# Six buffers of a streaming transformer kernel allocated at other places in SBUF

### What does this kernel compute?

```
for li in range(2):                                   # first block
    x = x + 0.5 * swiglu(rmsnorm(x), ffn_w_in, ffn_w_out)
    x = x + (hgrn2_mixer if li == 0 else mla_mixer)(rmsnorm(x))
    x = x + 0.5 * swiglu(rmsnorm(x), ffn_w_in, ffn_w_out)
    x = x + sigmoid(rmsnorm(x) @ ple_w_gate) * (p @ ple_w_in)
x = rmsnorm(x, final_norm)
for layer in range(2):                                # second block
    x = x + (even_mixer if layer == 0 else odd_mixer)(rms_norm(x))
    x = x + conv_ffn(rms_norm(x), ffn_w_up, conv_w, conv_b, ffn_w_down)
```

### What does the change do?

Six allocations are made at another point of the list, behind `zero` and ahead of `eps`. No instruction is added, removed or moved on any engine, and each reads and writes the same tensors as before.

```diff
         x = sb("x", [P, KD, SEQ])
-        x_hi = sb("x_hi", [P, KD, SEQ], F32R)
-        x_lo = sb("x_lo", [P, KD, SEQ], F32R)
         par = sb("par", [P, N_PARAMS])
...
         zero = sb("zero", [P, 512], F32R)
+        x_hi = sb("x_hi", [P, KD, SEQ], F32R)
+        x_lo = sb("x_lo", [P, KD, SEQ], F32R)
+        c_hi = sb("c_hi", [P, 2, SEQ], F32R)
+        c_lo = sb("c_lo", [P, 2, SEQ], F32R)
+        q_both = sb("q_both", [P, KD, SEQ], F32R)
+        x_lo_2 = sb("x_lo_2", [P, KD, SEQ], F32R)
         eps = sb("eps", [P, 1])
         work = sb("work", [P, 10880])
         small = sb("small", [P, 64])
         lat = tmp[:, 0:4, :]
-        c_hi = sb("c_hi", [P, 2, SEQ], F32R)
-        c_lo = sb("c_lo", [P, 2, SEQ], F32R)
-        q_both = sb("q_both", [P, KD, SEQ], F32R)
         q_hi, q_lo = q_both[:, 0:4, :], q_both[:, 4:8, :]
-        x_lo_2 = sb("x_lo_2", [P, KD, SEQ], F32R)
```

### What does the profiler show before the change?

The page is one execution under the profiler, slowest core; times in us unless marked ns, Lnnn a source line. Parts: engine busy times, 40 slices in busy tenths (PEclk is TensorE's granted clock), DMA queues, the critical chain, the costliest instruction groups (busy, mean ns, idle before and its releaser), DMA issues.

```text
span 1875.0 us, 36715 instructions
## 1 busy us (share of the span) xinstructions
PE 1796.4 (96%) x14496; PEld 1765.3 (94%) x14496; DVE 1212.7 (65%) x1764; ACT 960.3 (51%) x1091; POOL 356.2 (19%) x280
## 2 busy tenths in 40 slices
PE   7999999989999999997998999989899999999999
PEld 7999999979999899996998999988799999989998
DVE  6555689975555665555666655565487776567776
ACT  5444677674444744443333534475365555555453
POOL 2000400020005500034565000366500011020001
PEclk9999999999999999998999999999899999999999
DMA  5556323335554455533343455443344553344452
GB/s 214 217 184 232 125 102 112 131 109 195 185 187 163 152 183 187 190 123 108 118 126 132 180 179 182 181 142 132 127 156 166 182 188 138 128 160 179 179 199 92
DMA packets 45169, 298.25 MB, mean 159 GB/s; under 512 B 5025, under 2 KB 5409, under 8 KB 15921
## 3 DMA queue, kind: packets, MB, share of 16 engines
q1 hardware_dynamic: 45104, 297.38, 44.6%
HBM read 296.31 MB, written 1.05 MB: 159 GB/s over the span
## 4 chain that ended last, share of the span: by engine, by line
PE 79%; DVE 11%; ACT 5%; issue 3%; DMA 1%; POOL 0%; SPq 0%; ACTq 0%; DVEq 0%
PE wk L371 15%; PE wk L373 15%; PE wk L372 15%; PE acc L371 9%; PE acc L373 8%; PE acc L372 8%; DVE x_lo L448 2%; DVE sumsq L669 1%; PE wk L382 1%; PE wk L381 1%; PE wk L383 1%; PE wk L1023 1%; DVE x L413 1%; ACT w_hi L317 1%; ACT tmp L610 1%
## 5 line engine op out<-in xcount | busy, mean ns | idle before, releaser
L317 ACT ACTIVATE w_hi<-raw 128x2048 fp32r<-128x2048 f32 (+5 forms) x300 | 532.5, 1783 | 433.7 <-PE wk L373 361.7
L372 PE MATMUL wk<-x_lo,w_hi 128*128 128x256 f32 x2560 | 726.0, 284 | 0.0
L371 PE MATMUL wk<-x_hi,w_hi 128*128 128x256 f32 x2208 | 631.6, 286 | 16.6 <-DVE x_lo L448 13.0
L2532 POOL TENSOR_TENSOR w_lo<-raw,w_hi 128x512 fp32r<-128x512 f32 (+1 forms) x274 | 355.5, 1331 | 1503.8 <-ACT w_hi L317 1503.8
L373 PE MATMUL wk<-x_hi,w_lo 128*128 128x256 f32 x2208 | 626.4, 284 | 0.0
L343 DVE TENSOR_TENSOR w_lo<-raw,w_hi 128x2048 fp32r<-128x2048 f32 (+2 forms) x218 | 484.1, 2222 | 169.6 <-ACT w_hi L317 169.6
L372 PEld LDWEIGHTS wk<-x_lo,w_hi 128*128 128x128 f32 x2560 | 491.8, 192 | 0.6
L371 PEld LDWEIGHTS wk<-x_hi,w_hi 128*128 128x128 f32 x2208 | 425.2, 193 | 20.0 <-DVE x_lo L448 14.4
L373 PEld LDWEIGHTS wk<-x_hi,w_lo 128*128 128x128 f32 x2208 | 424.9, 192 | 0.0
L371 PE MATMUL acc<-h_hi,w_hi 128*128 128x256 f32 x1376 | 393.4, 286 | 18.6 <-DVE h_lo L2121 4.8
L372 PE MATMUL acc<-h_lo,w_hi 128*128 128x256 f32 x1376 | 388.7, 283 | 0.0
(11 more groups left out here) (312 smaller groups left out, 2184.4 us busy)
## 6 DMA issues: line engine op xcount, KB each, us to landing
raw<-w_ffn_loop SPq DMA_DIRECT2D x120, 1024.0 KB, 4.8
raw<-w_conv_loop SPq DMA_DIRECT2D x60, 1024.0 KB, 4.8
raw<-w_mla_loop SPq DMA_DIRECT2D x18, 768.0 KB, 4.2
raw<-w_hgrn_loop SPq DMA_DIRECT2D x10, 896.0 KB, 4.5
raw<-w_ple_gate SPq DMA_DIRECT2D x8, 1024.0 KB, 4.8
raw<-w_odd_loop SPq DMA_DIRECT2D x10, 768.0 KB, 4.2
raw<-w_even_loop SPq DMA_DIRECT2D x6, 1024.0 KB, 4.8
raw<-w_odd_proj SPq DMA_DIRECT2D x6, 1024.0 KB, 4.8
```

Of the source, the lines that this page charges most:

```text
L317: nc.scalar.activation(w_hi[slot][:, 0:n], raw[slot][:, 0:n], ACT.Copy).then_inc(S("hi_ready"), 1)
L371: nc.tensor.matmul(dst, hi, a_hi, start=start, stop=False, skip_group_check=True)
L372: nc.tensor.matmul(dst, hi, a_lo, start=False, stop=False, skip_group_check=True)
L2532: last = nc.gpsimd.tensor_tensor(w_lo[slot][:, a:b], raw[slot][:, a:b], w_hi[slot][:, a:b].bitcast(F32), ALU.subtract)
```

### How fast was the old version?

| | us |
|---|---|
| median of 3 runs | 1878.69 |
| the three runs | 1873.72, 1878.69, 1879.76 |
| the profiled execution, its own time | 1876.79 |
| its span, first to last instruction | 1875.0 |
| TensorE (PE) busy in it | 1796.4 |
| VectorE (DVE) busy | 1212.7 |
| ScalarE (ACT) busy | 960.3 |
| GpSimd (POOL) busy | 356.2 |

### What happened to the run time?

Run time went down by 0.87%.

The changed kernel ran in 1858.88 us (median of five runs, 1854.48 to 1861.51) against 1876.26 (1873.72 to 1879.76) for the kernel before on the same chip: a ratio of 0.9913, 95% interval 0.9894 to 0.9932. It is faster by 17.4 us, where 15.4 were forecast. The profiled execution took 1861.51, 1.8 more than its span.

A forecast was written before the change was run, and what follows sets the result against it. TensorE, busy for 96% of the span, was taken to bound the kernel. Gains of 12.1 us (feed-forward loops), 2.9 (rest) and 0.4 (token tiles) sum to 15.4, taking 1876.79 to 1861 us, range 1832 to 1876.

The forecast's parts named there:

- The bound: Whole kernel: TensorE, busy 96% of the span, sets the time by matmul count times the distance between two starts.
- The loops: Feed-forward loops, six parts of ten bodies of 96: 5760 matmuls gain 2.1 ns each, 12.1 us.
- The rest: Openings, latents, gates and mixers: 1370 of 2784 matmuls counted at 2.1 ns each, a gain of 2.9 us.
- The token tiles: Token tiles of 256 columns with x: 384 matmuls from 119.8 towards 117.9 ns, half reaching the end, 0.4 us.
- Writes at nothing: ScalarE's and VectorE's writes into the moved buffers, and their readings, keep their durations; the change in cost was put at nothing.
- No change: Matmul cadence: the two streams have own ports and order makes 120 against 117.9 ns; 1877 us, chance 0.14.
- Slower: Moved buffers' matmuls: only long gaps, say 125 ns, cost 36 us more, 1912 us; chance 0.06.
- Lower still: Matmuls fall to 113.3 ns: 7130 of them gain 47.8 us, 1829 us, or 1816 with h's; chance 0.17.
- The inference under it: TensorE's streamed and loaded addresses hinder each other by their difference over multiples of 128: 120.0 against 117.9 ns.

The follow-up runs named there:

- h at 128: Changed kernel with 64 unused bytes ahead of h_hi and 64 ahead of tmp: h at difference 128, x, q and c at 192; 1842.21 us, ratio 0.9816.

### Why was the prediction right?

**The bound.** TensorE's cadence set the time: its busy time fell and the span with it, and no engine or transfer became late.

**The loops, 12.1 us forecast.** x's 96 took 11.31 us where 11.3 were forecast, the body 16.96 where 16.97 were. Sixty bodies at 0.22 us less are 13.2 us. It is a little more than 12.1 because 120.0 became 117.8 and not 117.9. Not all of it is seen in the profiled execution: the first body of `ffn2` began there with a stretch at half clock, which before had ended ahead of that body (below).

**The rest, 2.9 us forecast.** The experiments split the gain by buffer instead: 9.8 us for x and 2.6 for the second pair and the latents. By the forecast's 2.1 ns the ten bodies of `ffn2` are 2.0 of those 2.6, and the other five parts 10.1, so openings, gates and latents gave little or nothing that these medians can tell, and 2.9 was if anything too much. Against the medians of the first comparison (17.4 less 13.2) it would be 4.2 with the token tiles. The two don't differ by more than their intervals.

**The token tiles, 0.4 us forecast.** This term was mis-sized. The matmuls of 256 columns went not to 117.9 but, in eight of eleven runs, to between 113.4 and 115.0 ns (a few waits of over 200 ns left out): the faster pace that h had shown in the earlier trace rows, which the forecast kept as a bound. In the odd layer's last four runs that is 192 x 6 ns = 1.2 us. The period may be the reason: here the weights are streamed and x is loaded, so that streamed less loaded is -64. Over 128 that is 64, h's place; over 256 it is 192, where the fast pace was seen most. No run separates this from a draw between two paces.

**Writes at nothing.** Right: 500 and 498 ns as before.

**The rivals.** "No change" (the streams have ports of their own and order makes the cadence) is out: h in its own order slowed to 120.0 when only the difference changed. "Slower" did not come at 64; that such a place exists is shown by 208 with its 123.3. "Lower still" came for token tiles and not for the loops: at 64 all 54 bodies with x stayed at 117.8. By the Trainium skill, page SBUF — State Buffer, section SBUF: two separate sides, TensorE's weight loads read through a port of their own and it waits for no one at SBUF. The trace does not agree, as far as cadences tell: moving the weights against the activations by 64 bytes made 118.7 to 120.0 of 117.8 ns.

**The inference under it.** That two streams hinder each other by how their addresses lie holds as far as the relation goes. The period taken for it, 128 bytes, was wrong, and made no difference in the loops only because the change gave x the same remainder over 1024 as h, so that every period that divides 1024 put x where h already was. What happens inside, collisions or something else, no run shows.

### What carries over to other kernels?

Where TensorE is full, divide starts by counts and compare the cadences of matmuls of one shape: 120.0 against 117.9 ns was 0.9% of this kernel, and changing nothing but the order of allocations won it. What counted was the activation's address less the weights', over multiples of 256 bytes: 0, 96 and 128 were slow, 64 steady in all loops, 192 with h at 128 best (ratio 0.9816). Try such layouts by running them several times, since some have two paces and the fastest one seen (113.3 ns in one loop) need not be what the next loop gets.

### What did the runs show of the hardware that was not expected?

- *A cadence by address difference.* Loop bodies, ns per matmul, two values where two paces were seen: 0: 120.0. 32: 116.7. 64: 117.8 (113.3 for some runs of h outside the loops, four runs of 48 in the kernel before). 96: 120.0, uneven. 128: 120.0 or 118.7 in one kernel, 119.0 in another. 160: 117.4 or 118.7. 192: 113.3 or 117.8 (to 114.0 behind another difference). 208: 117.8, 118.3 or 123.3. 224: 118.3. Where token tiles stream the weights, the list fits best with the sign turned: c at 96 gave 117.3, as 160 does, and c at 32 gave 118.1 to 118.5, as 224 does. x at 64 mostly gave 113.4; x at 192 gave the odd layer 117.9 (in "h at 128"), but c at 192 mostly gave 113.5 there in the `mla` mixer, so these two places have two paces each.
- *Two paces that last.* At 192, with everything there, whole loops ran at 113.3 or 117.8 ns with the same instructions and addresses.
- *None of it seen at the lower clock.* The windows below, of the kernel before with the second pair at 96, and then of the changed kernel with it at 64, are the end of the opening of `ffn2` and the start of its first loop body:

```profile
652.33:654.04 1.71, 1.71 (x9) 1.71 (x9) 1.48 (x4) 1.37 (x2) 0.00 (x0) 0.50 0.02 10
```

```profile
651.52:654.51 2.99, 2.99 (x16) 2.99 (x15) 2.82 (x3) 2.97 (x3) 0.00 (x0) 0.50 0.00 0
```

  The granted clock is 0.50, the level of 1.2 GHz, in the changed kernel behind a wait of TensorE of 2.12 us for VectorE. The first and the last of nine starts lie 1.71 us apart and those of fifteen 2.99, over 8 and 14 distances 213.75 and 213.6 ns, the same within the rounding: one distance at both differences. Of the 2.2 ns that lie between 96 and 64 at the higher level (120.0 and 117.8) nothing is seen. With the half of 213.6, 106.8 ns, as an estimate of what 256 columns take at 2.4 GHz, the cadences of 113.3 to 120.0 are 6.5 to 13.2 ns above it. The stretches lie at other places from one profiled execution to the next, which is why `ffn2` gained less in the profiled execution than the other loops.
